# First attention: who scales the outputs, and when they are turned

### Which function is being tuned?

```python
s = jnp.einsum('bhmqd,bhmkd->bhmqk', qi, k) * ATTN_SCALE + bias      # two maps m
p = jax.nn.softmax(jnp.where(allowed, s, -jnp.inf), axis=-1)
attn = p[:, :, 0] - lam * p[:, :, 1]
return jnp.einsum('bhqk,bhkd->bhqd', attn, v)
...
o = rms_norm(o, subln_g) * (1.0 - lam_init)
```

### What does the change do?

The scaling of an output goes from VectorE to ScalarE. VectorE did it at the end of step g for output g-3; ScalarE does it at the end of step g for output g-4, behind the exponential of the second map and ahead of the square. The transposes of four finished outputs and the copies of them come one step later.

```diff
@@ tensor
-                if g >= 4 and (g - 4) % TPB == TPB - 1:
-                    out_transposes((g - 4) // TPB)
+                if g >= 5 and (g - 5) % TPB == TPB - 1:
+                    out_transposes((g - 5) // TPB)
@@ vector
-            def output(g):
-                dve.wait_ge(pv_done, g + 1)
-                if g >= SLOTS:
-                    dve.wait_ge(sq_done, g - SLOTS + 1)
-                    dve.wait_ge(out_turned, (g - SLOTS) // TPB + 1)
-                nc.vector.tensor_scalar(out[:, g % SLOTS, :], o_ps[g % 2][:, :], inv_sum[:, g % 8, 0:1], None, ALU.mult).then_inc(out_done, 1)
-
-            for g in range(G + 3):
+            for g in range(G + 1):
...
-                if g >= 3:
-                    output(g - 3)
@@ scalar
+            def outputs(g):
+                act.wait_ge(pv_done, g + 1)
+                if g >= SLOTS:
+                    act.wait_ge(sq_done, g - SLOTS + 1)
+                    act.wait_ge(out_turned, (g - SLOTS) // TPB + 1)
+                nc.scalar.activation(out[:, g % SLOTS, :], o_ps[g % 2][:, :], ACT.Copy, scale=inv_sum[:, g % 8, 0:1]).then_inc(out_done, 1)
...
-                if g >= 4 and (g - 4) % TPB == TPB - 1:
-                    out_leaves((g - 4) // TPB)
+                if g >= 5 and (g - 5) % TPB == TPB - 1:
+                    out_leaves((g - 5) // TPB)
                 if g < G:
                     exponentials(g, 1)
                 if 4 <= g < G + 4:
+                    outputs(g - 4)
                     squares(g - 4)
```

### What does the profiler show before the change?

The page is one execution under the profiler, slowest core; times in us unless marked ns, Lnnn a source line. Parts: engine busy times, 40 slices in busy tenths (PEclk is TensorE's granted clock), DMA queues, the critical chain, the costliest instruction groups (busy, mean ns, idle before and its releaser), DMA issues. The chain is left out here.

```text
span 2573.0 us, 46411 instructions
## 1 busy us (share of the span) xinstructions
PE 2390.8 (93%) x17864; PEld 1979.2 (77%) x17864; DVE 1524.9 (59%) x2879; ACT 1139.8 (44%) x2400; POOL 1072.9 (42%) x853
## 2 busy tenths in 40 slices
PE   5999999997999998899979999899997999998998
PEld 4777778875878877678767888788886888887887
DVE  6444665435898896756554423744223888887555
ACT  4333343333777776612133333433332666665221
POOL 6777768772000002211058877678874201100000
PEclk9999999997999999999989999999998999999999
DMA  3555434457565224657334444344433453443452
GB/s 129 174 172 176 153 124 156 142 170 161 119 144 111 62 96 140 176 190 279 130 123 164 164 115 143 112 156 160 143 99 121 156 193 133 161 157 112 160 201 82
DMA packets 220746, 376.77 MB, mean 146 GB/s; under 512 B 54980, under 2 KB 108912, under 8 KB 219504
## 3 DMA queue, kind: packets, MB, share of 16 engines
q1 hardware_dynamic: 199376, 296.21, 36.0%
q0 software_dynamic: 19792, 75.50, 9.9%
q10 hardware_dynamic: 1360, 2.10, 0.2%
HBM read 236.33 MB, written 142.90 MB: 147 GB/s over the span
## 5 line engine op out<-in xcount | busy, mean ns | idle before, releaser
L1092 PE MATMUL p_acc<-p_operands,p_w_hi 128*128 128x512 f32 x1600 | 612.0, 393 | 5.7 <-DVE p_full_out L959 5.5
L1092 PE MATMUL p_acc<-share,p_w_hi 128*128 128x512 f32 x1024 | 385.3, 397 | 12.0 <-DVE p_operands L735 5.7
L310 POOL TENSOR_TENSOR p_w_lo<-p_w_raw,p_w_hi 128x512 fp32r<-128x512 f32 x240 | 333.2, 1397 | 151.1 <-ACT p_w_hi L573 150.8
L1092 PEld LDWEIGHTS p_acc<-p_operands,p_w_hi 128*128 128x128 f32 x1600 | 302.7, 190 | 67.7 <-POOL p_w_raw L328 4.7
L1092 PE MATMUL p_acc<-share,p_w_lo 128*128 128x512 f32 x896 | 350.7, 391 | 0.0
L573 ACT ACTIVATE p_w_hi<-p_w_raw 128x512 fp32r<-128x512 f32 x252 | 156.6, 624 | 245.5 <-POOL p_w_raw L328 106.5
L1092 PE MATMUL p_acc<-share_low,p_w_hi 128*128 128x512 f32 x624 | 249.3, 400 | 12.0 <-DVE p_operands L735 6.1
L1092 PE MATMUL p_acc<-share_low,p_w_lo 128*128 128x512 f32 x624 | 245.2, 393 | 0.0
L1092 PEld LDWEIGHTS p_acc<-share,p_w_hi 128*128 128x128 f32 x1024 | 192.4, 189 | 54.0 <-DVE p_operands L735 8.5
L865 DVE SCALAR_TENSOR_TENSOR p_lo_out<-p_full_out,p_hi_out 128x512 fp32r<-128x512 f32 x116 | 122.6, 1057 | 182.5 <-ACT p_hi_out L590 182.5
L1898 DVE CUSTOM_DVE_ANT_0 c_prob<-c_logits,c_bias 128x640 f32<-128x640 f32 (+4 forms) x256 | 179.5, 739 | 65.6 <-PE c_logits L1812 49.5
(11 more groups left out here) (283 smaller groups left out, 4771.1 us busy)
## 6 DMA issues: line engine op xcount, KB each, us to landing
scr_qh<-p_hi_out SPq DMA_DIRECT2D x116, 256.0 KB, 2.5
scr_ql<-p_lo_out SPq DMA_DIRECT2D x116, 256.0 KB, 2.6
p_w_raw<-in_w_in_even POOLq DMA_DIRECT2D x26, 1024.0 KB, 7.5
scr_gt<-p_hi_out SPq DMA_DIRECT2D x128, 128.0 KB, 2.0
ready_w<-in_w_in_odd POOLq DMA_DIRECT2D x16, 1024.0 KB, 7.0
p_w_raw<-in_w_in_odd POOLq DMA_DIRECT2D x16, 1024.0 KB, 6.9
share<-scr_qh SPq DMA_DIRECT2D x28, 512.0 KB, 8.4
share<-scr_ql SPq DMA_DIRECT2D x28, 512.0 KB, 9.6
```

Source lines behind the costliest of these rows:

```text
L310: nc.gpsimd.tensor_tensor(w_lo[:, k, :, :], w_source(e, k), w_hi[:, k, :, :].bitcast(F32), ALU.subtract).then_inc(w_made, 1)
L1092: last = nc.tensor.matmul(bank[:, :], wt[:, k, c, :], at[k][:, c, :], start=starts and step == 0, stop=step == 3 * HK - 1, skip_group_chec ...
```

### How fast was the old version?

| | |
|---|---|
| kernel, median of 3 | 2573.3 us |
| profiled execution, its own time | 2574.83 us |
| its span | 2573.0 us |
| TensorE busy, of the span | 2390.8 us (93%) |
| VectorE busy | 1524.9 us (59%) |
| ScalarE busy | 1139.8 us (44%) |
| mean granted clock of TensorE | 0.975 |
| the 64 scalings of outputs on VectorE | 619.5 to 973.0 us, median 348 ns |

### What did the forecast say?

It took TensorE and VectorE as both full late in a head (42.66 and 42.50 of 45 us). Terms 8 + 6 + 5 - 6 = 13 us more, taken whole into the end, gave 2586 us, range 2570 to 2600.

### Faster or slower?

Change in run time: +1.3%.

| | before | after |
|---|---|---|
| median | 2573.3 us (4 runs) | 2610.67 us (4 runs, 2605.33 to 2614.75) |
| ratio | | 1.0133, 95% interval 1.0117 to 1.015 |
| profiled execution, its own time | 2574.83 us | 2605.33 us |
| its span | 2573.0 us | 2603.5 us |
| TensorE / VectorE / ScalarE busy | 2390.8 / 1524.9 / 1139.8 us | 2390.7 / 1511.3 / 1161.6 us |

The changed kernel is slower by 1.33%, about 34 us; the interval of the ratio is 30 to 39 us, and the medians of the table lie 37 us apart. Its profiled execution is the fastest of its four runs and, by its span, 30.5 us longer than the one before; the traces can explain those 30.5 us and not the spread above them. The spread goes with the mean granted clock of TensorE: 2605.33 us at 0.976, 2609.4 at 0.974, 2611.94 at 0.973 and 2614.75 at 0.971. TensorE has the same work, VectorE lost 14 us of busy time and ScalarE gained 22.

What follows compares the result with a forecast made beforehand.

Steps and rivals of the forecast that it cites:

- The way and the cause: First attention: slower, chance 0.72, as TensorE's weighted sum waits for ScalarE's output behind the second map's exponential.
- six long steps of each head: Where the sum's new wait was expected in each head: 0.2 to 0.5 us a step, 8 us over four heads.
- Long steps: Six in each head: the sum starts later, delaying VectorE's last minima, 0.2 to 0.5 us each, 8 us in all.
- The turn of the head: Passing to the next head, the sum waits until about 873.7 instead of starting at 872.21: 1.5 us, four times, 6 us.
- The later turns: Turns a step on put ScalarE's copy ahead of an exponential that gates TensorE: 0.3 us in each of 16, 5 us.
- VectorE's relief: 64 operations of 0.35 us leave VectorE, up to 22 us; credited 0.1 us a step, 6 us, as TensorE is full.
- ScalarE's load: In a late stretch ScalarE has 11 us to spare, room for 64 operations of about 0.3 us; no cost term.

### Why was the prediction right about the way and the mechanism, and wrong about the size?

The kernel is slower by 34 us (1.0133, interval 1.0117 to 1.015) chiefly because TensorE's weighted sum of a step now waits for an output that ScalarE gives only behind the exponential of the second map. With the scaling put ahead of that exponential, and all else as in the changed kernel, it took 2581.75 us, 1.0022 of before: the order is worth 1.11%, about 29 us.

- **The way and the cause** were forecast: slower, by the sum's new wait. The trace has it, 33.5 us in 47 steps. A kernel that had only such a wait for the exponential added, and no other change, was already 16 us slower.
- **The step that failed: "six long steps of each head" and the turn, and no others.** The prediction looked for the wait where the exponential is longest. It is as large or larger in the four steps of 5 to 8 key tiles, 0.6 to 1.4 us each. There the sum stands ahead of the second map's logits in TensorE's order, the logits ahead of the minima, of the exponential, of the output, and the output ahead of the next sum. The steps became as long as that ring: 17.14 us for four in place of 13.87, which is 3.3 us a head and about 13 us in all that the sum of the prediction lacked. With the scaling put ahead of the exponential where it gates these sums, and nowhere else, the kernel was 0.62% (16 us) faster than the changed one; in the traces the stage was 12.8 us shorter, and these steps took 13.75 us.
- **Long steps, 8 us forecast.** Measured in the seven steps of 9 to 15 tiles: waits of 0.2 to 0.5 us each, 2.48 us a head, 10 us in all. The long step that was read closely lost 0.48 us, where 0.35 were reckoned. Right.
- **The turn of the head, 1.5 us forecast.** Right: the sum starts 1.6 us later behind the start of the long exponential than before (2.50 us in place of 0.89). TensorE waited 2.04 us, as it was also free sooner: before, it was first held up for 0.51 us by the copy of the turned outputs, which now stands a step later. The step grew by 2.52 us; the other 0.9 us came after the sum, where that copy now stands ahead of the next exponential. At the last turn the granted clock fell to 0.50 behind a wait of 2.21 us and cost 1.5 us more; the forecast had no such term.
- **The later turns, 5 us forecast as 0.3 us in each of 16.** With the scaling left on VectorE they alone cost 4 us (1.0016, interval 1.0005 to 1.0027); what they cost beside the new wait was not run by itself. The size was right and the place was not: it lies nearly all in the one short step at the turn of each head, which grew by 1.30 us. That TensorE has no long logits to make meanwhile there is a reading, not tested.
- **VectorE's relief, 6 us credited.** No gain was found. Two kernels differ in the engine of the scaling and its place in the step, both with later turns and with no sum waiting for an output. They took 1.0022 of before (ScalarE, ahead of the exponential, interval 1.0012 to 1.0032) and 1.0016 (VectorE, interval 1.0005 to 1.0027). This is the relief less what ScalarE's load costs: with the same turns the move gained nothing, though a gain of some 2 us lies within the intervals. TensorE was as full as VectorE before, 42.66 against 42.50 us of 45, and that was reason to credit little.
- **ScalarE's load** was rightly left out: with 64 idle scaled copies more on ScalarE the kernel took 2577.02 us, 1.0006, interval 0.9997 to 1.0015.

So the forecast's 13 us lacked 13 us of steps left out and 6 us credited for nothing: 32 us. The other terms nearly cancel: 10 us against 8 in the long steps, and 10 against 11 for the turn of the head and the later turns together, since the 2.52 us of that step hold both. The traces have 31.1 us up to the end of the stage and 30.5 us in all; the runs have 34 by their ratio. The runs of the changed kernel spread from 2605 to 2615 us, the slower the lower their mean granted clock (0.976 to 0.971). What lowers it in some of them no trace shows, as only the fastest was profiled.

More accumulators should let the sum run ahead of the output. That was not tried: the two buffers of logits (4 KB a partition each), the buffer of transposes (4 KB) and the two accumulators, if each has a bank of its own, leave no bank free. The Trainium skill, "PSUM — Partial Sum Buffer", section "Specifications (TRN2)", has 8 banks of 2 KiB a partition; no run here shows this limit.

### What carries over to other kernels?

The operation that empties an accumulator decides when the matmuls that fill it next may start. Before it is moved to another engine, follow its release to the waiting matmul in every kind of step, the short ones too, and add up the ring that it closes; if the ring is longer than the step, it is the new step. Put such an operation ahead of long work on its new engine, not behind it: here that alone was worth 29 of 34 us. Where two engines are equally full, do not count on a gain from relieving one of them: here none was found.

### What did the runs show of the hardware?

ScalarE's scaling of a 128x128 tile from the accumulator took 350 ns in the mean behind the exponential and 359 ns ahead of it, against 348 ns on VectorE: for this size the engines cost the same. A square of such a tile out of the other memory took 295 ns in the kernel before, so 0.3 us was too little for the scaling.

The granted clock of TensorE stayed at 1.00 between 785 and 870 us although its busy time there fell from 82.27 to 74.19 us of 85 with the change, and it stayed there through waits of 2.04 us at the turns between heads. Behind the wait of 2.21 us at the end of the last head it fell to 0.50 for about 3 us, and 16 matmuls of the sum took 3.53 us in place of 2.02. In the kernel with the scaling ahead in the steps of 4 to 7 tiles alone the same wait of 2.21 us was there and the clock stayed at 1.00 (977 to 981 us). So the length of the wait alone does not tell whether the clock falls.
